# The router's first half between the last output products, and four other orders of work changed

## What was changed

Five orders of work change. (1) The first 16 router matmuls (chunks 0 to 3) move into the output projection of layer 1, ahead of its last 12 product matmuls; around turn_last stand 3 and 5 matmuls on zeros, and the two later groups of such matmuls grow by one each. (2) The first dense turn_act moves from ahead of the next gate products to between their two halves. (3) In the last down product, the two first output blocks take their first weight unit before the wait for the second half of aT_lo. (4) DVE's gate multiplications for c = 0 run one unit earlier than those for c = 1. (5) In the last norm POOL multiplies tile 0 by the gain as soon as x is complete, ACT scales it by the root, DVE does tile 1 alone, and four stores of 256 KB take the place of two of 512 KB.

```diff
-WARM_START, WARM_X, WARM_PLACES, WARM_SLOTS, WARM_END = 16, 2, 6, 4, 12
+WARM_START, WARM_X, WARM_ADDED, WARM_SPLIT, WARM_PLACES, WARM_SLOTS, WARM_END = 16, 2, 3, 5, 7, 5, 12
...
-            for t in range(NT):
-                sp.wait_ge(dve_step, base[key][2] + STAGE_SHAPES["last_norm"][2] - 2 * (NT - 1 - t))
-                sp.dma_start(out_ap[0, t * P:(t + 1) * P, :], nat[:, t, :]).then_inc(stored, 16)
-            sp.wait_ge(stored, 16 * NT)
+            for c in range(2):
+                for t in range(NT):
+                    if t:
+                        sp.wait_ge(dve_step, base[key][2] + 3 + c + 1)
+                    else:
+                        sp.wait_ge(last_scaled, c + 1)
+                    cs = slice(c * 512, (c + 1) * 512)
+                    sp.dma_start(out_ap[0, t * P:(t + 1) * P, cs], nat[:, t, cs]).then_inc(stored, 16)
+            sp.wait_ge(stored, 64)
...
                     gains(A["final_norm_g"])
+                    pool.wait_ge(gains_in, 32)
+                    for c in range(2):
+                        cs = slice(c * 512, (c + 1) * 512)
+                        pool.wait_ge(last_added, c + 1)
+                        pool.tensor_tensor(nat[:, 0, cs], x[:, 0, cs], gain_row[:, cs], ALU.mult).then_inc(gained, 1)
...
+            def route(ks):
+
+                for k in ks:
+                    h_ready(3, k)
+                    for t in range(NT):
+                        ts = slice(t * P, (t + 1) * P)
+                        o = PB[0][:, t * 2 * NE:(t + 1) * 2 * NE]
+                        parts = router_parts[:, k, :, :].rearrange("p h e -> p (h e)")
+                        pe.matmul(o, hT_hi[:, k, ts], parts, start=k == 0 and t == 0, stop=False)
+                        last = pe.matmul(o, hT_lo[:, k, ts], parts, start=False, stop=k == KC - 1 and t == 1)
+                return last
...
                 elif name == "router":
-                    for k in range(KC):
-                        if k == 2:
-                            turn_last(1)
-                        h_ready(3, k)
...
+                    keep_warm(MB[0], WARM_ADDED)
+                    turn_last(1)
+                    keep_warm(MB[0], WARM_SPLIT)
+                    last = route(range(4, KC))
...
                                 turn_x(n, [(2, [0]), (3, [0])], False)
+                                if layer:
+                                    pe.wait_ge(dve_step, base[("router", 1, 0)][2])
+                                    route(range(4))
...
                 pe.wait_ge(silu_made, c)
-                wide(u0 + 4, o, 0, src, tiles)
+                first_turn = (lambda: turn_act(0, NT)) if opens and tiles == NT else None
+                wide(u0 + 4, o, 0, src, tiles, between=first_turn)
...
                 wide(FFN0 + 2, 0, 2, (hT_hi, hT_lo), NT)
-                turn_act(0, NT)
                 ffn_loop(FFN0, 0, 0, (hT_hi, hT_lo), NT)
...
+                def part(n, i):
+                    t, cc = ((0, 0), (1, 0), (0, 1), (1, 1))[n]
+                    hi, lo = (row_view(w[slot_of(u + i)]) for w in (w_hi, w_lo))
+                    for k in range(2):
+                        ts, cs = slice(t * P, (t + 1) * P), slice(cc * 512, (cc + 1) * 512)
+                        last = product(MB[2 * t + cc][:, :], (aT_hi[:, 2 * i + k, ts], aT_lo[:, 2 * i + k, ts]),
+                                       (hi[:, k, cs], lo[:, k, cs]), False, i == 1 and k == 1)
+                    return last
+
+                pe.wait_ge(aT_lo_made, NF * 2 - 1)
+                lo_ready(u, 0)
+                part(0, 0)
+                part(1, 0)
                 pe.wait_ge(aT_lo_made, NF * 2)
                 lo_ready(u + 1, 0)
...
+                for n in range(4):
+                    if n > 1:
+                        last = part(n, 0)
                         if n == 3:
                             last.then_inc(unit_used, 1)
+                    last = part(n, 1)
+                    if n == 3:
+                        last.then_inc(unit_used, 1)
...
+            act_e.wait_ge(dve_step, base[("last_norm", DEPTH, 0)][2] + 3)
+            for c in range(2):
+                cs = slice(c * 512, (c + 1) * 512)
+                act_e.wait_ge(gained, 4 + c + 1)
+                act_e.activation(nat[:, 0, cs], nat[:, 0, cs], ACT.Copy, scale=r_all[:, 4, 0:1]).then_inc(last_scaled, 1)
...
                     if u > N_MIX and r == 0 and u <= N_LAYER - 4:
...
+                        gate_products(layer, (u - N_MIX) // 5 - 1, 1, u0 + u)
                     for name, arg in PLANS[layer].get(u, []):
                         stage(name, layer, arg)
+                    if u > N_MIX and r == 4 and u < N_LAYER - 4:
+                        gate_products(layer, (u - N_MIX) // 5, 0, None)
```

More of the change, by code:

```diff
@@ L104 @@
     "bounds": (0, 1, 9),
-    "mix_norm": (1, 6, 3), "ffn_norm": (0, 5, 3), "last_norm": (0, 5, 7),
+    "mix_norm": (1, 6, 3), "ffn_norm": (0, 5, 3), "last_norm": (0, 5, 5),
     "pool_means": (0, 0, 13), "pool_out": (1, 1, 1),
@@ L333, in build @@
             sem(n) for n in ("y_hi_made", "y_lo_made", "scattered", "moe_added", "last_added"))
-        stored = sem("stored")
+        stored, last_scaled = sem("stored"), sem("last_scaled")
         ORDER = stage_order()
@@ L885, in turn_last, with wide @@
                 turn_x(2 * layer + 1, [(2, [1]), (3, [1])], True)
-            def wide(u, turns, bank0, src, tiles, n=None, job=None):
+            def wide(u, turns, bank0, src, tiles, n=None, job=None, between=None):
                 for half in range(2):
@@ L904, in wide @@
                     last.then_inc(unit_used, 1)
+                    if half == 0 and between:
+                        between()
             def down(u, turns, c, tiles, final, opens=False):
@@ L1448, in last_norm @@
                 dve.wait_ge(gains_in, 32)
[L1449 to L1453, removed]
+                for c in range(2):
+                    cs = slice(c * 512, (c + 1) * 512)
+                    inc(v.scalar_tensor_tensor(out=nat[:, 1, cs], in0=x[:, 1, cs], scalar=r_all[:, 4, 1:2],
+                                               in1=gain_row[:, cs], op0=ALU.mult, op1=ALU.mult))
                 end(key)
@@ L1787, in split_h, with gate_products @@
                     rest(h_lo[:, t, cs], nat[:, t, cs], h_hi[:, t, cs]).then_inc(h_lo_made, 1)
+            def gate_products(layer, i, c, u):
+                for t in range(NT):
+                    if (c, t) == (1, 1):
+                        dve.wait_ge(unit_used, u)
+                    else:
+                        dve.wait_ge(branch_done, 12 * layer + 3 * i + 2 * c + t + 1)
+                    cs = slice(c * 512, (c + 1) * 512)
+                    v.tensor_tensor((sig if i else nat)[:, t, cs], gate_bank(c, t)[:, :], sig[:, t, cs],
+                                    ALU.mult).then_inc(branch_out, 1)
             def add_out(layer, c, t, u):
```

## What the kernel has to compute

```python
for layer in range(2):
    h = rmsnorm(x, norm_mix_g[layer])
    branches = four mixers of the columns of h @ w_in[layer]
    for bi, o_b in enumerate(branches):
        gate_b = jax.nn.sigmoid(gate_logits[..., bi * D_MODEL:(bi + 1) * D_MODEL])
        merged = merged + gate_b * (o_b @ w_branch[layer, bi])
    x = x + merged @ w_out[layer]
    h = rmsnorm(x, norm_ffn_g[layer])
    if layer == 0: ffn = (silu(h @ w_gate) * (h @ w_up)) @ w_down
    else:          ffn = moe_ffn(h, ...)      # logits = h @ router, then the two best experts
    x = x + ffn
return rmsnorm(x, final_norm_g)
```

## Where the time went without the edit

| | before |
|---|---|
| time, median of 3 runs | 1815.85 us (1814.99 to 1818.81) |
| the profiled execution's own time | 1816.34 us |
| span of its profile | 1814.5 us |
| PE busy | 1792.3 us (99%) |
| DVE busy | 1383.0 us (76%) |
| ACT busy | 1106.5 us (61%) |
| POOL busy | 50.5 us (3%) |
| mean granted PE clock | 0.993 |
| share of PE in the chain that ended last | 95% |

### Profiler output for the unedited kernel

How to read it: one execution, slowest core, us unless ns; L and a number is a source line. 1 busy time by engine, 2 the same in 40 slices (tenths; PEclk the granted TensorE clock), 3 DMA queues, 4 the chain that set the end, 5 groups by cost and what they waited for, 6 DMA issues and landing times.

```text
span 1814.5 us, 25216 instructions
## 1 busy us (share of the span) xinstructions
PE 1792.3 (99%) x8748; PEld 1472.3 (81%) x8748; DVE 1383.0 (76%) x1248; ACT 1106.5 (61%) x922; POOL 50.5 (3%) x55
## 2 busy tenths in 40 slices
PE   9999999999999999999999999999999999999997
PEld 9888877888798888888878878878878888788786
DVE  6668865545466688678898888898888888988887
ACT  5564354443445643557677767677677677777675
POOL 2001110000000011300000000000000000000000
PEclk9999999999999999989999999999999999999998
DMA  9544446555545444469999899999899999999992
GB/s 330 167 160 131 155 157 197 180 185 185 162 140 165 160 134 151 157 223 365 358 321 373 326 350 362 328 348 368 320 352 361 324 365 356 324 368 328 354 347 107
DMA packets 207743, 478.46 MB, mean 264 GB/s; under 512 B 7936, under 2 KB 12160, under 8 KB 207568
## 3 DMA queue, kind: packets, MB, share of 16 engines
q1 hardware_dynamic: 206576, 474.10, 74.2%
q0 software_dynamic: 1120, 3.73, 0.7%
HBM read 476.75 MB, written 1.05 MB: 263 GB/s over the span
## 4 chain that ended last, share of the span: by engine, by line
PE 95%; issue 2%; DVE 2%; ACT 1%; DVEq 0%; ACTq 0%
PE PB L572 21%; PE PB L574 21%; PE PB L573 21%; PE MB L572 7%; PE MB L574 7%; PE MB L573 7%; PE PB L930 2%; PE MB L743 2%; PE MB L983 1%; PE MB L982 1%; PE PB L595 1%; PE MB L721 1%; DVE w_lo L1401 1%; PE MB L713 0%; ACT w_hi L1054 0%
## 5 line engine op out<-in xcount | busy, mean ns | idle before, releaser
L1401 DVE TENSOR_TENSOR w_lo<-raw,w_hi 128x2048 fp32r<-128x2048 f32 x455 | 1024.4, 2270 | 258.5 <-ACT w_hi L1054 255.9
L1054 ACT ACTIVATE w_hi<-raw 128x2048 fp32r<-128x2048 f32 x455 | 863.9, 1901 | 250.0 <-PE PB L574 200.3
L572 PE MATMUL PB<-w_hi,e_hi 128*128 128x512 f32 x896 | 357.0, 398 | 0.5 <-DVE w_lo L1401 0.5
L573 PE MATMUL PB<-w_lo,e_hi 128*128 128x512 f32 x896 | 354.8, 396 | 0.0
L574 PE MATMUL PB<-w_hi,e_lo 128*128 128x512 f32 x896 | 354.7, 396 | 0.0
L572 PE MATMUL PB<-w_hi,hT_hi 128*128 128x512 f32 (+2 forms) x608 | 233.5, 384 | 1.4 <-issue 1.4
L574 PE MATMUL PB<-w_hi,hT_lo 128*128 128x512 f32 (+2 forms) x608 | 229.6, 378 | 0.0
L573 PE MATMUL PB<-w_lo,hT_hi 128*128 128x512 f32 (+2 forms) x608 | 229.0, 377 | 0.0
L572 PE MATMUL MB<-w_hi,aT_hi 128*128 128x512 f32 x560 | 226.5, 405 | 1.6 <-DVE aT_lo L1405 1.6
L574 PE MATMUL MB<-w_hi,aT_lo 128*128 128x512 f32 x560 | 221.0, 395 | 0.0
L573 PE MATMUL MB<-w_lo,aT_hi 128*128 128x512 f32 x560 | 221.0, 395 | 0.0
(11 more groups left out here) (299 smaller groups left out, 1696.1 us busy)
## 6 DMA issues: line engine op xcount, KB each, us to landing
raw<-in_moe_w_gate SPq DMA_DIRECT2D x112, 1024.0 KB, 6.5
raw<-in_moe_w_up SPq DMA_DIRECT2D x112, 1024.0 KB, 5.9
raw<-in_moe_w_down SPq DMA_DIRECT2D x112, 1024.0 KB, 6.0
raw<-in_w_in SPq DMA_DIRECT2D x50, 1024.0 KB, 5.2
raw<-in_ffn_w_gate SPq DMA_DIRECT2D x14, 1024.0 KB, 5.0
raw<-in_ffn_w_up SPq DMA_DIRECT2D x14, 1024.0 KB, 5.0
raw<-in_ffn_w_down SPq DMA_DIRECT2D x14, 1024.0 KB, 4.9
raw<-in_w_branch SPq DMA_DIRECT2D x8, 1024.0 KB, 4.9
```

The source lines that it names most:

```text
L572: pe.matmul(out, lhs[0], rhs[0], start=first, stop=False)
L573: pe.matmul(out, lhs[0], rhs[1], start=False, stop=False)
L1054: act_e.activation(w_hi[slot_of(u)][:, 0:n], raw[u % RAW][:, 0:n], ACT.Copy).then_inc(hi_made, 1)
L1401: v.tensor_tensor(w_lo[slot_of(u)][:, 0:n], raw[u % RAW][:, 0:n], w_hi[slot_of(u)][:, 0:n].bitcast(F32), ALU.subtract).then_inc(lo_made, 1)
```

## Forecast, written ahead of the run

PE was taken to bound the kernel, 99% busy with 95% of the chain of waits. Dense stage -3.0, router +1.8 and end -1.0 summed to -2.2 us: 1813.6 us, range 1811.4 to 1815.8.

## Measured

The kernel needs nearly the same time, 0.26% less.

The change made the kernel faster, by about twice what was forecast: 1811.29 us median after it against 1816.04 us before it, a ratio of 0.9974 with a 95% interval of 0.9964 to 0.9984, that is 2.9 to 6.5 us less and 4.7 us in the middle. The profiled execution took 1810.13 us with a span of 1808.3 us; the one before had 1814.5 us.

A forecast was written before the change was run, and what follows sets the result against it.

The forecast's parts named there:

- PE's waits in the dense stage: Dense stage: filling PE's two waits, for the second half of aT_lo and for the first act, gives 3.0 us less together.
- wait of 1.5 us ahead of the first dense turn_act: Dense stage: half a gate product covers PE's 1.5 us wait for the first act; 1.4 us was taken there.
- wait of 1.6 us ahead of the last down product: Dense stage: some 2.8 us of products cover PE's 1.6 us wait for the second half of aT_lo.
- The weight unit feared to be late: Dense stage: the delayed turn brings the next weight unit to 0.2 us ahead of its use; PE waiting there could slow the kernel.
- the one on the router: Output projection, layer 1: sixteen moved router matmuls delay the last output product and the chain into the experts, 1.8 us lost.
- at the end: Last norm: splitting DVE's 2.74 us over DVE and ACT takes about 1.4 us; with four store issues, 1.0 us less.
- POOL's multiplications: Last norm: a sign of a slower end, about 1818 us, if they slow DVE's last additions and dense weights come late.
- The gate multiplications: Earlier gate multiplications free banks that PE shows no wait for, so they bring nothing.

## Review

### Why the prediction was right in its direction and wrong in its size

The forecast was 1813.6 us with a range of 1811.4 to 1815.8 us, 2.2 us less than before; measured were 1811.29 us and 4.7 us less (2.9 to 6.5). The direction was right; the time fell just below the range.

The main cause of the measured gain is PE's waits in the dense stage that the change filled, as forecast: with the router part undone and the other four parts kept, the kernel still took 1812.61 us against 1816.02 us, ratio 0.9980 (0.9970 to 0.9989), about 3.6 us of the 4.7 us (3.4 us by the medians). That holds all four other parts, the last norm's 0.7 us among them; no run sets them back one by one, and the share of each is read from the traces. There PE's wait of 1.5 us ahead of the first dense turn_act (the transposes of the SwiGLU products) is gone and the lead (how much earlier the changed kernel is in its trace) grew by 1.7 us, and its wait of 1.6 us ahead of the last down product is gone and the lead grew by 1.9 us: 3.6 us in all where 3.0 us were forecast. The weight unit feared to be late was in time.

The step that failed is the one on the router: "the whole chain into the experts comes 1.8 us later, and nothing comes back". The first half is right: the 16 moved matmuls start every 0.11 us, and turn_last, the transposes of the last quarter of x, loses 1.77 us of its lead. The second half is wrong. The change also puts eight matmuls on zeros around turn_last, and the forecast gave them no term at all. They keep PE's clock up. Before the change the granted clock was 0.50 from about 767.3 to 784.3 us, while experts were chosen and tokens gathered; after it, 1.00. From turn_last to the first expert product PE takes 11.63 us instead of 16.69 us, 5.06 us less. Two losses stand against that: the 1.8 us of the move, and 1.7 us in the first expert. There the faster PE saves 2.3 us on its first twelve products, but waits 2.95 us instead of 0.45 us for the next weight unit, and then runs some 3.4 us at 0.50, which costs another 1.6 us.

That the matmuls on zeros do it, and not the move, was tested by setting each back, with the other four parts kept. With the router's matmuls moved and no zeros added the kernel took 1814.97 us; with the zeros added and the router's matmuls where they were, 1809.82 us; with only the eight around turn_last 1810.92 us, with only the two later ones 1814.31 us. With zeros around turn_last the ratios to the kernel before are 0.9969 to 0.9974, without them and with the move 0.9993 and 0.9996: about 4 us. With the router's matmuls where they were, the zeros brought 2.8 us by the medians (1812.61 to 1809.82 us). The unchanged kernel agrees: its executions at a mean granted clock of 0.996 or more had a median of 1813.3 us, those at 0.994 or less 1816.5 us. The move brings nothing: by the medians it costs 2.4 us without zeros and 1.5 us with them, each about as large as its interval. By the traces it costs 1.8 us against the kernel before, and 0.7 us beside the zeros, which cost 1.1 us themselves where the router's matmuls already fill the same waits. So the whole router part is worth some 1 us (1812.61 us without it, 1811.29 us with it, with overlapping intervals; alone on the kernel before 0.4 to 0.8 us, not measurable), where a loss of 1.8 us was forecast. This is some 3 us, more than the whole error of 2.5 us; the other four parts brought 3.4 to 3.6 us where 4.0 us were forecast, and so took a little of it back.

The smaller steps: at the end 1.0 us was forecast and 0.67 us came, since four stores are issued in 2.09 us. POOL's multiplications did not slow DVE. The gate multiplications were taken as nothing; between the dense stage and the router the lead grew by 0.28 us. In each layer's mixers a wait of PE of 0.7 us is gone, and one of 0.4 us stands some 50 us further on. In layer 0 the lead is 0.85 us at 130 us and only 0.06 us at 207 us; what took it back was not followed up.

What the profile before could have told: its page gives the clock as a mean over a fortieth of the span, 45 us, and there the slice from 771 to 816 us shows an 8 between nines. The granted clock of the stretch between the router and the first expert, asked for by itself, is 0.50 for 17 us; the forecast took the router's rows without it.

### What to carry to other kernels

Where PE passes through a chain of small steps, ask for the granted clock of that stretch before summing durations: a slow stretch behind it is part of the price of the chain, and busy time hides it. A few matmuls on zeros in the waits of such a chain can be worth more than moving real work out of it: here eight of them brought 2.8 to about 4 us. They cost nothing where they end before the wait does (1.89 us from the turn to the next router matmul with and without them), and 1.1 us where real work already filled the waits. A faster stretch is worth only what the engines that feed the next one allow, so look at the first wait behind it: here it grew from 0.45 to 2.95 us.

### What the runs showed of the hardware that was not expected

The clock fell where PE was hardly idle. With the router part undone it dropped to 0.50 in the midst of sixteen back-to-back matmuls of 16 columns, 0.6 us after a wait of 0.44 us, and stayed there for about 20 us; PE counts as busy 3.56 of 4.00 us in that stretch. Eight matmuls of 128 columns on zeros, in waits of 0.9 and 1.2 us, kept it at 1.00. Zeros as such did not: before the change it fell at about 767.3 us while six such matmuls were running.

A low clock did not last equally long: about 17 us in the kernel before, 20 us with the router part undone, 7 us with the router moved and no zeros. Behind the wait for a weight unit in the first expert (2.76 to 2.95 us) it was low for 3.4 us in the changed kernel and for some 6 us with the router part alone, and with only the eight around turn_last it did not fall at all. One profile can show a mild or a bad case, so the timed runs decide.

Matmuls of 128 x 512 started every 0.23 us at 1.00 and every 0.43 us at 0.50; those of 16 columns every 0.11 and 0.21 us. The narrow ones slow down with the clock although they have almost no columns to stream. The gather's matmuls of 128 columns also started every 0.11 and 0.21 us, so in these kernels 16 columns were no quicker than 128.
